# A two-layer decoder step in float32: hidden chunks placed in pairs, and another order of the first weight units

## What was changed

`hh` and `hl` get the placing of `xh` and `xl`: two chunks in 2304 bytes. The room this takes is found by moving the small tiles of the even layer, and the constants that only it needs, over `hl`, and a tile of the pooling over `hh`. In the first group, x comes in pieces of two chunks, each followed by its high and low halves; the squares go to four buffers of their own and are summed on VectorE, the ones product follows the eighth unit, in two halves in columns of PSUM that the group doesn't use; group 0 is taken out after that, while the second group goes to banks 4 to 7. Twelve small products stand ahead of the first unit. Some steps of the even layer are made a few units earlier or later. The core of the diff:

```diff
-        hh = put("hh", [P, FC, T], after("wlo"), F32R)
-        hl = put("hl", [P, FC, T], after("hh"), F32R)
+        hh_t = put("hh", [P, FC // 2, PAIR], after("wlo"), F32R)
+        hl_t = put("hl", [P, FC // 2, PAIR], after("hh"), F32R)
+        hh, hl = (z[:, :, 0:2 * T].rearrange("p a (b t) -> p a b t", b=2) for z in (hh_t, hl_t))
...
-        hh_c, hl_c = ([z[:, c, :] for c in range(FC)] for z in (hh, hl))
+        hh_c, hl_c = ([z[:, c // 2, c % 2, :] for c in range(FC)] for z in (hh, hl))
...
+        def qbank(q):
+
+            return 4 if q else 0
...
+            def load_x(p):
+                cs = slice(2 * p, 2 * p + 2)
+                sp.dma_start(x[:, cs, :], a["x_chunks"][:, cs, :]).then_inc(d_x[p], 16)
+
+            load_x(0)
+            sp.dma_start(raw[:, 0, COLS:2 * COLS], w_even[P:2 * P, 0:COLS]).then_inc(raw_head, 16)
             for g in range(3):
                 for j in range(IN_UNITS):
-                    load(U_EVEN + IN_UNITS * g + j, w_even, 2 * P * j, COLS * g)
+                    if g == 0 and j == RING:
+                        load_x(4)
+                        load_x(5)
+                    if g or j:
+                        load(U_EVEN + IN_UNITS * g + j, w_even, 2 * P * j, COLS * g)
                     if g == 0 and j < 3:
-                        cs = slice(4 * j + 4, 4 * j + 8)
-                        sp.dma_start(x[:, cs, :], a["x_chunks"][:, cs, :]).then_inc(d_x[j + 1], 16)
+                        load_x(j + 1)
+                    if g == 0 and j in (4, 5):
+                        load_x(j + 2)
...
+            pe.wait_ge(ms_done, 2)
+            for k in range(12):
+                pe.matmul(ps[:, 7, 0:P], ones[:, :], ones[:, :], start=True, stop=True)
...
             def norm_sum(m):
+                pe.wait_ge(acc_sum, m + 1)
                 if m == 0:
-                    pe.wait_ge(acc_done, 3)
-                    chunks = 4
+                    for k in range(2):
+                        mm = pe.matmul(ps[:, k, T:T + T // 2], ones[:, :], acc4[:, 0, k * (T // 2):(k + 1) * (T // 2)], start=True, stop=True)
                 else:
-                    pe.wait_ge(acc_sum, m)
-                    chunks = 1
-                for t in range(chunks):
-                    mm = pe.matmul(ps[:, 4, 0:T], ones[:, :], acc4[:, t, :], start=t == 0, stop=t == chunks - 1)
+                    mm = pe.matmul(ps[:, 4, 0:T], ones[:, :], acc4[:, 0, :], start=True, stop=True)
                 mm.then_inc(ss_done, 1)
...
-                if u == 0:
-                    pe.wait_ge(xl_first, 1)
-                elif g == 0:
-                    pe.wait_ge(xl_done, j // 2 + 1)
-                unit(U_EVEN + u, xh, xl, 2 * j, 0, j == 0, j == IN_UNITS - 1, single=True,
-                     taken=(3 * g - 2, G_EVEN + g) if g and j == 0 else None)
-                if u == 5:
+                if g == 0:
+                    pe.wait_ge(xl_done, j + 1)
+                if g == 2 and j == 0:
+                    pe.wait_ge(rot_read, 1)
+                unit(U_EVEN + u, xh, xl, 2 * j, 4 if g == 1 else 0, j == 0, j == IN_UNITS - 1, single=True,
+                     taken=(3 * g - 2, G_EVEN + g) if g > 2 and j == 0 else None)
+                if u == 7:
                     norm_sum(0)
                 for q, (c0, n) in enumerate(((0, 4), (4, 4), (8, 2))):
-                    if u == IN_UNITS * q + 8:
+                    if u == (10, 16, 24)[q]:
                         qk_sum(q, n)
-                    if u == IN_UNITS * q + 13:
+                    if u == (14, 21, 29)[q]:
                         qk_rot(q, c0, n)
...
+            act.dma_start(raw[:, 0, 0:COLS], w_even[0:P, 0:COLS]).then_inc(raw_full[0], 16)
+
+
+            def head_hi(p):
+
+                act.wait_ge(d_x[p], 16)
+                for c in (2 * p, 2 * p + 1):
+                    ins = act.activation(xh[c], x[:, c, :], ACT.Copy, scale=vec[:, V_MIX + c:V_MIX + c + 1])
+                ins.then_inc(xh_done, 1)
+
+            def head_squares(g):
+
+                dst = (acc4, sq4, gbuf, ubuf)[g]
+                act.activation(dst[:, :, :], x[:, 4 * g:4 * g + 4, :], ACT.Square).then_inc(sq_done, 1)
...
+            for p in range(AHEAD):
+                head_hi(p)
+                split_hi(act, p)
...
+                if u < IN_UNITS - AHEAD:
+                    head_hi(u + AHEAD)
+                if 1 <= u < 5:
+                    head_squares(u - 1)
+                if u == 3:
+                    act.dma_start(cst[:, :], a["consts"][:, 0:C_KEEP]).then_inc(d_cst, 16)
+                    act.dma_start(cst_e[:, :], a["consts"][:, C_KEEP:C_ALL]).then_inc(d_cst, 16)
+                if u == 8:
...
+            def head_lo(p):
+
+                dve.wait_ge(xh_done, p + 1)
+                for c in (2 * p, 2 * p + 1):
+                    ins = dve.scalar_tensor_tensor(xl[c], x[:, c, :], vec[:, V_MIX + c:V_MIX + c + 1], xh[c].bitcast(F32),
+                                                   ALU.mult, ALU.subtract)
+                ins.then_inc(xl_done, 1)
...
+            def sum_squares(m):
+
+                dve.wait_ge(acc_done, 3 * m + 3)
+                own(dve.tensor_tensor(acc4[:, 0:2, :], acc4[:, 0:2, :], acc4[:, 2:4, :], ALU.add))
+                dve.tensor_tensor(acc4[:, 0, :], acc4[:, 0, :], acc4[:, 1, :], ALU.add).then_inc(acc_sum, 1)
+
+            def add_head():
+
+                dve.wait_ge(sq_done, 4)
+                dve.tensor_tensor(gbuf[:, :, :], gbuf[:, :, :], ubuf[:, :, :], ALU.add).then_inc(acc_done, 1)
+                dve.wait_ge(acc_done, 2)
+                dve.tensor_tensor(acc4, acc4, gbuf[:, :, :], ALU.add).then_inc(acc_done, 1)
+                sum_squares(0)
...
+            for p in range(AHEAD):
+                head_lo(p)
+                split_lo(dve, p)
...
+                if u < IN_UNITS - AHEAD:
+                    head_lo(u + AHEAD)
+                if u == 3:
+                    add_squares(0, 1)
+                if u == 4:
+                    add_head()
+                if u == 8:
                     norm_factor(0)
-                if u == 0:
-                    norm_rest(2, 8, V_MIX)
-                if u == 2:
-                    norm_rest(3, 12, V_MIX)
-                if u in (0, 2, 4):
-                    add_squares(0, u // 2 + 1)
+                    take(G_EVEN, lambda t: qk[:, t, :], rstd[:, :], done=U_EVEN + IN_UNITS)
...
+                    if 0 < g < 3:
+                        take(G_EVEN + g, lambda t: qk[:, 4 * g + t, :] if 4 * g + t < 10 else vF[:, t - 2, :], rstd[:, :], done=done,
+                             bank=4 if g == 1 else 0)
...
-                    at = slice(0, 4) if i is None else bass.ds(dve.snap(i * 4), 4)
+                    at = slice(0, 2) if i is None else bass.ds(dve.snap(i * 2), 2)
                     dve.wait_ge(hh_done, at_turn(dve, i, 1, it + 1))
-                    dve.tensor_tensor(hl[:, at, :], ubuf[:, :, :], hh[:, at, :].bitcast(F32), ALU.subtract).then_inc(hid_done, 1)
+                    dve.tensor_tensor(hl[:, at, :, :], by_two(ubuf[:, :, :]), hh[:, at, :, :].bitcast(F32), ALU.subtract).then_inc(hid_done, 1)
```

More of the change, by code:

```diff
@@ L83 @@
 NVEC = 104
-C_ID, C_BLK, C_ROT, C_COS, C_SIN, C_MASK, C_TRI, C_CNT = 0, 128, 256, 384, 648, 912, 1168, 1232
+C_ID, C_BLK, C_ROT, C_TRI, C_CNT = 0, 128, 256, 384, 448
 C_ROW = C_CNT + 4 * 16
-C_ALL = C_ROW + NB
+C_KEEP = C_ROW + NB
+C_COS, C_SIN, C_MASK = C_KEEP, C_KEEP + T, C_KEEP + 2 * T
+C_ALL = C_MASK + 2 * P
 K3 = 72
@@ L177, in decoder_step @@
         ones = put("ones", [P, P], after("seed"))
-        cst = put("cst", [P, C_ALL], after("ones"))
+        cst = put("cst", [P, C_KEEP], after("ones"))
         vec = put("vec", [P, NVEC], after("cst"))
@@ L251, in decoder_step @@
         raw_up = [sem(f"raw_up{s}") for s in range(RING)]
+        raw_head = sem("raw_head")
         hi_done = sem("hi_done")
@@ L271, in decoder_step @@
         hid_done = sem("hid_done")
-        d_first = sem("d_first")
-        d_x = [sem(f"d_x{g}") for g in range(4)]
+        d_x = [sem(f"d_x{p}") for p in range(KC // 2)]
         d_cst = sem("d_cst")
@@ L287, in decoder_step @@
         qrot = sem("qrot")
+        rot_read = sem("rot_read")
         qk_ready = sem("qk_ready")
@@ L368, in decoder_step, with by_two @@
         d_y = [sem("d_y0"), sem("d_y1")]
+        def qbank(q):
+            return 4 if q else 0
+        def by_two(z):
+            return z.rearrange("p (a b) t -> p a b t", b=2)
         def at_turn(eng, i, step, first):
@@ L403, in split_hi @@
                 act.wait_ge(units_done, free)
-            for dst, src in zip(pieces(whi, n, True), pieces(raw, n)):
+            for k, (dst, src) in enumerate(zip(pieces(whi, n, True), pieces(raw, n))):
+                if n == 0 and k == 1:
+                    act.wait_ge(raw_head, 16)
                 ins = act.activation(dst, src, ACT.Copy)
@@ L563, in qk_sum @@
                 for t in range(n):
```

(99 more changed lines are left out.)

79 lines of the change are left out of this document (35 added, 44 removed).

## The computation

```python
def run_trunk(x, ...):
    for layer in range(2):
        h = rms_norm(x, norm_mix[layer])
        if layer % 2 == 0:
            z = h @ w_in_even                  # 2048 x 4608: q, k, v and three parts of the gated conv
            y = concat(window_attention(...), zb * short_conv(zc * zh)) @ w_out_even    # 2048 x 2048
        else:
            z = h @ w_in_odd                   # gated linear attention and pooling
            y = concat(oc, od) @ w_out_odd
        x = x + y
        h = rms_norm(x, norm_ffn[layer])
        x = x + (silu(h @ w_gate[layer]) * (h @ w_up[layer])) @ w_down[layer]   # 2048 x 5632, 5632 x 2048
```

## Baseline

| | |
|---|---|
| time, median of 3 runs | 2253.87 us (2252.63 to 2259.41) |
| time of the profiled execution | 2259.57 us, span 2257.8 us |
| granted TensorE clock, mean | 0.992 |
| TensorE busy | 2237.8 us (99%) |
| VectorE busy | 1217.8 us (54%) |
| ScalarE busy | 952.4 us (42%) |
| DMA | 405.13 MB, mean 179 GB/s |

### One profiled run, no edit

How to read it: one execution, slowest core, us unless ns; L and a number is a source line. 1 busy time by engine, 2 the same in 40 slices (tenths; PEclk the granted TensorE clock), 3 DMA queues, 4 the chain that set the end, 5 groups by cost and what they waited for, 6 DMA issues and landing times.

```text
span 2257.8 us, 43613 instructions
## 1 busy us (share of the span) xinstructions
PE 2237.8 (99%) x18226; PEld 2214.4 (98%) x18226; DVE 1217.8 (54%) x1294; ACT 952.4 (42%) x1059; POOL 18.1 (1%) x20
## 2 busy tenths in 40 slices
PE   7999999999999999999999999999999999999999
PEld 7999999999999999999999999999999999999999
DVE  5777556555555554444465366564555555544443
ACT  6545345334343434444353335454444334343332
POOL 0000000000000000000000020000000000000000
PEclk9999999999999999999999899999999999999999
DMA  6654465655555565555564384555565655555553
GB/s 210 234 174 138 129 189 173 193 180 184 182 182 183 171 194 178 181 180 171 188 197 142 124 249 152 187 179 184 169 196 175 190 180 184 181 183 187 189 189 128
DMA packets 217579, 405.13 MB, mean 179 GB/s; under 512 B 15440, under 2 KB 29392, under 8 KB 217312
## 3 DMA queue, kind: packets, MB, share of 16 engines
q1 hardware_dynamic: 201360, 384.94, 54.4%
q10 hardware_dynamic: 16112, 18.63, 2.5%
HBM read 395.67 MB, written 9.93 MB: 180 GB/s over the span
## 4 chain that ended last, share of the span: by engine, by line
PE 96%; DVE 1%; ACT 1%; DMA 1%; issue 0%; SPq 0%; ACTq 0%; DVEq 0%
PE ps L515 61%; PE ps L521 30%; DMA raw<-in_w_in_even 1%; PE ps L849 1%; PE ps L820 0%; PE ps L817 0%; ACT whi L405 0%; DVE wlo L414 0%; PE ps L859 0%; PE ps L596 0%; PE ps L887 0%; PE ps L614 0%; PE ps L605 0%; PE ps L550 0%; ACT xh L956 0%
## 5 line engine op out<-in xcount | busy, mean ns | idle before, releaser
L414 DVE TENSOR_TENSOR wlo<-raw,whi 128x1024 fp32r<-128x1024 f32 (+1 forms) x746 | 885.1, 1201 | 832.0 <-ACT whi L405 830.9
L405 ACT ACTIVATE whi<-raw 128x1024 fp32r<-128x1024 f32 (+1 forms) x746 | 765.2, 1038 | 906.1 <-PE ps L521 886.5
L515 PE MATMUL ps<-xh,whi 128*128 128x264 f32 x3904 | 802.2, 287 | 10.7 <-ACT whi L405 9.4
L515 PE MATMUL ps<-xl,whi 128*128 128x264 f32 x3904 | 794.1, 285 | 0.0
L515 PEld LDWEIGHTS ps<-xh,whi 128*128 128x128 f32 x3904 | 606.7, 190 | 19.1 <-DVE xl L1336 8.3
L515 PEld LDWEIGHTS ps<-xl,whi 128*128 128x128 f32 x3904 | 605.5, 190 | 0.0
L521 PE MATMUL ps<-xh,wlo 128*128 128x264 f32 x3904 | 559.0, 284 | 0.0
L521 PEld LDWEIGHTS ps<-xh,wlo 128*128 128x128 f32 x3904 | 507.3, 189 | 0.0
L515 PE MATMUL ps<-hh,whi 128*128 128x264 f32 x1920 | 391.3, 285 | 1.3 <-DVE gbuf L1326 1.3
L515 PE MATMUL ps<-hl,whi 128*128 128x264 f32 x1920 | 391.4, 285 | 0.0
L515 PEld LDWEIGHTS ps<-hh,whi 128*128 128x128 f32 x1920 | 298.3, 189 | 1.5 <-issue 1.5
(11 more groups left out here) (210 smaller groups left out, 589.3 us busy)
## 6 DMA issues: line engine op xcount, KB each, us to landing
raw<-in_w_gate SPq DMA_DIRECT2D x176, 512.0 KB, 4.1
raw<-in_w_up SPq DMA_DIRECT2D x176, 512.0 KB, 4.4
raw<-in_w_down SPq DMA_DIRECT2D x176, 512.0 KB, 3.7
raw<-in_w_in_even SPq DMA_DIRECT2D x72, 512.0 KB, 4.2
raw<-in_w_in_odd SPq DMA_DIRECT2D x66, 512.0 KB, 3.7
raw<-in_w_out_odd SPq DMA_DIRECT2D x32, 512.0 KB, 4.1
raw<-in_w_out_even SPq DMA_DIRECT2D x16, 512.0 KB, 4.6
raw<-in_w_out_even SPq DMA_DIRECT2D x32, 256.0 KB, 4.1
```

Of the source, the lines that this page charges most:

```text
L405: ins = act.activation(dst, src, ACT.Copy)
L414: ins = dve.tensor_tensor(dst, src, hi.bitcast(F32), ALU.subtract)
L515: pe.matmul(ps[:, bank + t, 0:T], whi[:, s, c:c + P], r[k0 + kk], start=first and kk == 0 and m == 0, stop=False)
```

## Expected

TensorE, busy for 99% of the span, was taken to set the end. From 2253.9 us, 10 us for the first group and 8 us for units over hh and hl came off: about 2236 us, range 2229 to 2245.

## Measured

The edit saved 1.2% of the run time.

The changed kernel takes 2228.07 us (2226.58 to 2229.74), the kernel before in the same measurement 2253.96 us: 25.9 us less, ratio 0.9881 with a 95% interval of 0.9863 to 0.9899. The direction was as forecast; the time lies just under the low end of the range (2229).

A forecast was written before the change was run, and what follows sets the result against it.

The forecast's parts named there:

- The step that the placing of the moving chunks sets the pace of a unit: Units over hh take 2.92 us against 2.88 over xh; same matmul shape, so the difference is the placing of moving chunks.
- The term of 0.035 us for each of 240 units over `hh` and `hl`, 8 us: Output and down projections, 64 and 176 units: 0.035 us saved on each by the placing of xh and xl, 8 us.
- The term of 10 us, saved of the 13.4 that the first group loses: Even layer's first group: wait, most of the ones product and most of the slow units gone, 10 us saved of 13.4.
- the 2 to 3 us given back: Even layer's first group: 2 to 3 us lost again to a late start or ScalarE, with squares beside the split.
- The feared other side: Slower unit has another cause, head starves on x, bank waits cost more than saved: about 2262 us; slower 0.02.

## Afterwards

### Why the prediction was right in its direction and too small in both terms

**Where the 25.9 us came from.** TensorE sets the end in both kernels (busy for 99% and 100% of the span), and two parts of the change each took about 13 us from it: the new placing of `hh` and `hl` (12.6 us), and the new order of the even layer's first group of eight weight units (13.0 us). The first profile of the old kernel was of a long execution (span 2257.8 us), so the stages here are from a second profile of it (2251.1 us) and from that of the new one (2224.8 us):

| stage | before | after | less |
|---|---|---|---|
| start to the end of the even layer's input | 269.29 | 256.18 | 13.1 |
| output projection, even | 93.60 | 92.16 | 1.4 |
| gate and up, layer 0 | 507.33 | 507.33 | 0.0 |
| down, layer 0 | 258.14 | 253.44 | 4.7 |
| odd layer's input | 260.44 | 259.85 | 0.6 |
| output projection, odd | 93.99 | 92.25 | 1.7 |
| gate and up, layer 1 | 507.34 | 507.33 | 0.0 |
| down, layer 1, to the end | 260.97 | 256.26 | 4.7 |
| sum | 2251.1 | 2224.8 | 26.3 |

The four stages that read `hh` and `hl` give 12.6 us and the first group 13.0: the second group starts at 31.16 instead of 44.20 us. The two stages of gate and up and the odd layer's input, whose units read neither, show 0.6 us together.

**The step that the placing of the moving chunks sets the pace of a unit: right, shown.** With the old placing of `hh` and `hl` put into the changed kernel, and nothing else, the two down projections (the second to the end of its last product) took 258.1 and 258.3 us again, the output projections 93.6 and 94.0, and the kernel 2239.46 us, 0.9938 of the old one instead of 0.9881. Why the place counts is open, as said below.

**The term of 0.035 us for each of 240 units over `hh` and `hl`, 8 us: mis-sized.** It measured 0.0525 us, 12.6 us in all. The estimate came from one pair of rows over `hh` in the trace, 2.92 us apart, against 2.88, with something taken off for rounding. But the old units were not all alike. They took 2.947, 2.927, 2.937 and 2.937 us in turn, but for the first units of each 22, which took about 2.911 and 2.919; the rows that were read lie at such a start. The length of a whole stage, 258.14 us for 88 units, or 2.933 us each, stood in the same trace and would have given the mean over all kinds: 88 times 0.053 is 4.7 us, for each down projection.

**The term of 10 us, saved of the 13.4 that the first group loses: the losses were named rightly; the step that failed is the 2 to 3 us given back "for a late start or a wait on ScalarE".** The losses shrank as named: the wait for the sums fell from 5.34 to 0.46 us, the ones product from 3.3 us (start to next start; its row is longer, 3.89 us, as it overlaps with the next unit) to 0.47, the first unit from 4.79 to 3.04, the slow unit behind the product from 3.99 to 2.96, the second short wait from 1.08 to about 0.2. What stayed of them in the group is about 1.2 us (24.71 us from the first unit to the second group, less 23.04 for eight units and 0.47 for the product). But the start wasn't late: the first unit began 1.9 us earlier, at 6.45 instead of 8.34 us. And though one wait on ScalarE of 1.6 us came later, the stretch from the second group to the end of the even layer's input takes 225.0 us after and 225.1 us in the second profile before, so nothing shows there that had to be given back (in the profiled executions of all the kernels it takes 224.6 to 228.4 us). The first unit waits for ScalarE's high part of the first weights. Before, ScalarE stood waiting for the first two chunks of x until 6.24 us; after, it starts on them at 3.85 us, and with the weights' high part at 5.16 instead of 7.06 us. In the new kernel the load of these chunks is issued ahead of all weights, and the first unit's weights come in two halves; no run tried these loads alone, so that they are the cause is not shown. The twelve products hardly hold the start up: without them the first unit began at 6.35 us.

**What the order of the group is worth.** With the ones product put back behind the sixth unit, TensorE waited 6.35 us, ran the next unit at half pace (5.31 us instead of 2.88, granted clock 0.52), the second group started 8.5 us later, and the kernel took 2235.60 us, 7.5 us more. VectorE's sum ends at about 30.6 us in both kernels; the product was moved to where TensorE has two more units of work in front of it. That the sum ends 3.7 us earlier than in the old kernel (34.4 us) may have a part as well; no run took it back alone. In one execution without the twelve products ahead the first unit took 5.42 us instead of 3.04, and the second group started 1.3 us later. The Trainium skill, page "TensorE: Matmul & The Clock Gate", section "What's actually happening", says that the slow clock is the default and that activity releases it. The pace of the first unit agrees, with 5.42 us after idleness and 3.04 us after 5.4 us of products on a tile of ones, though the profile puts the granted clock at 1.00 in both.

**The feared other side.** That the shorter head would starve on x, and that the waits for banks in the second and third groups would cost more than is saved, didn't come: all waits of TensorE after the change add up to 4.2 us, 1.0 of it at the start.

**What stays open.** Why some places of the moving chunks are slower. A unit takes 2.880 us in every stage in which all pairs of both halves started at a multiple of 256 bytes. With pairs every 2112 bytes, both tiles starting at such a multiple, units took from 2.880 to 2.965 us; with the second tile 128 bytes further, mostly 2.927 to 2.947; with pairs every 2176 bytes, 2.906 and 2.961. So the place of a chunk counts, and how the two halves stand to each other counts as well, but no rule for single chunks came out: with 2112 bytes, pairs of one place modulo 256 took two different times (2.935 and 2.964 us at 128 bytes), and those at 192 bytes (2.886 and 2.898) were nearly as quick as it gets. The Trainium skill, page "SBUF — State Buffer", section "Operand start alignment", asks, as a matter of legality, that an operand starts at a multiple of its element size. All chunks here do, as they start at multiples of 32 bytes, and the measured pace still differs by up to 2.9% (2.964 against 2.880). Of the first group's 13.0 us, what the smaller ones product and the earlier start bring was not measured apart.

### What to carry to other kernels

In a kernel that TensorE fills, compare whole stages of equal matmuls by their length per unit, not by the busy mean of a matmul (285 and 283 ns here) or a pair of neighbouring rows: here 1.8% between two stages of the same shapes came from where the moving operand lies (2.933 and 2.880 us a unit), and the padding that removed it cost only room. Test the padding that is chosen: 2304 bytes for two chunks gave all of it, 2176 gave nothing in the down projections. And a product that waits for another engine's sum belongs behind as much of TensorE's other work as the users of its result allow. A wait there was paid twice: 6.35 us of idle time, and 2.4 us in the slow unit behind it.

### What the runs showed that was not expected

- The pace of a unit goes by its operands' places in a pattern that comes back: with the old placing, units of 2.947, 2.927, 2.937 and 2.937 us follow each other in two executions of the old kernel and in the changed one with the old placing put back. The gap from one matmul to the next says less. With pairs every 2304 bytes the starts in the last down projection lie 123 and 117 ns apart in turn in one execution, and 120 ns throughout in the one without the twelve products, where the placing is the same; the mean is 120.0 in both.
- The old kernel differs by 4.4 us in the odd layer's input from one execution to the next, along with the clock that was granted over the stage's small products (0.89 and 0.94 over 90 us). A single profile of 2257.8 us against one of 2224.8 us would have put 33 us down to a change that is worth 26.
- The row of the granted clock can miss a slow start: it says 1.00 for the first unit of the kernel without the twelve products ahead, whose matmuls start 0.44 us apart by two, where 0.24 is the pace at full clock.
